# The last norm of a two-block model: squares added during the down projection, output stored tile by tile

**Profiler page.** The page is one execution under the profiler, slowest core; times in us unless marked ns, Lnnn a source line. Parts: engine busy times, 40 slices in busy tenths (PEclk is TensorE's granted clock), DMA queues, the critical chain, the costliest instruction groups (busy, mean ns, idle before and its releaser), DMA issues.

```text
span 3261.5 us, 33519 instructions
## 1 busy us (share of the span) xinstructions
PE 2842.3 (87%) x11182; PEld 1730.2 (53%) x11182; DVE 1926.7 (59%) x4995; ACT 858.1 (26%) x1614; POOL 1221.8 (37%) x855
## 2 busy tenths in 40 slices
PE   8899998777777777777889999999999989999998
PEld 3344443232223222322268764788788867578876
DVE  8755667888888888888644683544022167254411
ACT  4632111111111111111121683222132257322211
POOL 4301334444444444444323231444444433134432
PEclk9999999999999999999989999999999999999999
DMA  3126999999999999999832111223222222122221
GB/s 123 39 78 239 360 354 363 422 421 421 421 421 421 422 420 414 414 418 414 330 123 86 35 61 52 84 96 104 89 85 91 84 82 76 39 84 96 99 90 69
DMA packets 122153, 696.32 MB, mean 213 GB/s; under 512 B 15063, under 2 KB 19303, under 8 KB 56056
## 3 DMA queue, kind: packets, MB, share of 16 engines
q0 software_dynamic: 74352, 543.06, 40.8%
q1 hardware_dynamic: 47176, 150.27, 13.8%
q10 hardware_dynamic: 496, 1.43, 0.2%
HBM read 692.36 MB, written 2.34 MB: 213 GB/s over the span
## 4 chain that ended last, share of the span: by engine, by line
PE 57%; DMA 26%; DVE 8%; ACT 4%; issue 4%; POOL 2%; SPq 0%; DVEq 0%; ACTq 0%; POOLq 0%
PE ps L536 31%; DMA arena<-in_peer_uv,arena 18%; PE ps L678 7%; DMA n<-in_peer_uv,arena 4%; DMA ring<-in_peer_uv,arena 3%; PE ps L413 3%; PE ps L627 3%; PE ps L1170 2%; PE ps L1186 2%; PE ps L1157 2%; PE ps L1751 2%; POOL arena L972 1%; DVE arena L908 1%; ACT arena L1208 1%; PE ps L1690 1%
## 5 line engine op out<-in xcount | busy, mean ns | idle before, releaser
L678 PE MATMUL ps<-arena 128*128 128x512 f32 x1560 | 736.6, 617 | 221.4 <-DVE arena L919 220.5
L433 POOL TENSOR_TENSOR w_lo<-ring,w_hi 128x1024 fp32r<-128x1024 f32 (+1 forms) x176 | 463.3, 2632 | 731.6 <-ACT w_hi L446 731.6
L972 POOL DMA_INDIRECT arena<-in_peer_uv,arena x390 | 419.1, 1075 | 699.2 <-PE ps L678 554.9
L678 PEld LDWEIGHTS ps<-arena 128*128 128x128 f32 x1560 | 290.2, 194 | 658.9 <-DVE arena L919 348.6
L908 DVE CUSTOM_DVE_ANT_0 arena<-arena,sq 128x1024 f32<-128x1024 f32 x390 | 462.5, 1223 | 231.7 <-DMA arena<-in_peer_uv,arena 231.5
L536 PE MATMUL ps<-n_hi,w_hi 128*128 128x512 f32 x1152 | 457.4, 397 | 5.9 <-ACT n_hi L473 5.6
L536 PE MATMUL ps<-n_lo,w_hi 128*128 128x512 f32 x1152 | 454.7, 399 | 4.6 <-DVE n_lo L478 4.5
L536 PE MATMUL ps<-n_hi,w_lo 128*128 128x512 f32 x1152 | 454.1, 394 | 0.0
L446 ACT CAST w_hi<-ring 128x1024 fp32r<-128x1024 f32 (+1 forms) x176 | 194.8, 1107 | 761.4 <-PE ps L536 760.6
L791 ACT ACTIVATE arena<-arena,tok_scale 128x2 f32<-128x2 f32 x256 | 75.5, 295 | 1085.2 <-DVE arena L908 1078.7
L536 PEld LDWEIGHTS ps<-n_lo,w_hi 128*128 128x128 f32 x1152 | 218.8, 190 | 58.6 <-DVE n_lo L478 9.8
(11 more groups left out here) (281 smaller groups left out, 3977.8 us busy)
## 6 DMA issues: line engine op xcount, KB each, us to landing
ring<-in_a_up SPq DMA_DIRECT2D x44, 512.0 KB, 3.3
ring<-in_b_up SPq DMA_DIRECT2D x44, 512.0 KB, 3.2
ring<-in_b_q SPq DMA_DIRECT2D x24, 512.0 KB, 3.3
ring<-in_a_down SPq DMA_DIRECT2D x16, 704.0 KB, 4.0
ring<-in_b_down SPq DMA_DIRECT2D x16, 704.0 KB, 3.9
ring<-in_a_in SPq DMA_DIRECT2D x20, 512.0 KB, 3.3
ring<-in_w_in SPq DMA_DIRECT2D x16, 512.0 KB, 3.3
ring<-in_w_q SPq DMA_DIRECT2D x16, 512.0 KB, 4.0
```

Source lines behind the costliest of these rows:

```text
L433: pool.tensor_tensor(w_lo[:, j % 2, 0:kt * P], ring[:, j, 0:kt * P], w_hi[:, j % 2, 0:kt * P], ALU.subtract).then_inc(split_lo, 1)
L678: mm = pe.matmul(bank(2 * (tt % 2) + q), diag[:, no % DIAGS, r, :], uvrow[p][r][:, D + 512 * q:D + 512 * q + 512], start=slot + r == 0, st ...
L972: pool.indirect_dma_start(uvrow[p][r], None, t["peer_uv"], bass.IndirectOffsetOnAxis(ap=expert_id[:, tt, slot + r:slot + r + 1], axis=0)). ...
```

**Starting point.**

- median of 3 runs: 3261.16 us
- profiled execution, its span: 3263.37 us, 3261.5 us
- TensorE busy: 2842.3 us, 87% of the span
- chain that ended last: PE 57%, DMA 26%, DVE 8%, ACT 4%, issue 4%
- a 512 KB weight unit from HBM (`in_a_up`), issue to landing: 3.3 us
- a 704 KB weight unit from HBM (`in_a_down`), issue to landing: 4.0 us
- ScalarE's rounding of one down-projection unit: 1.37 us, idle 6.11 us before it
- last product of the down projection ends: 3238.38 us

**Task.**

```python
for layer in range(DEPTH_2):
    ...                                     # attention, added to x
    x = x + swiglu(rmsnorm(x, norm_ffn[layer]), ffn_w_up[layer], ffn_w_down[layer])
return rmsnorm(x, final_norm)

def swiglu(h, w_up, w_down):
    a, b = jnp.split(h @ w_up, 2, axis=-1)
    return (jax.nn.silu(a) * b) @ w_down

def rmsnorm(x, g):
    x32 = x.astype(jnp.float32)
    y = x32 * lax.rsqrt(jnp.mean(x32 * x32, axis=-1, keepdims=True) + RMS_EPS)
    return (y * g.astype(jnp.float32)).astype(x.dtype)
```

**Change tried.** The last norm uses the helpers of the earlier norms. ScalarE squares each tile behind its residual addition, between two weight roundings of `b_down` (whose loop is unrolled), and at once scales the tile by its gain into `ns[k]`. VectorE adds the squares to one tile, TensorE makes one product for the mean, and after the reciprocal VectorE multiplies each `ns[k]` by it. Each tile is stored by itself, the even ones by SyncE's queue, the odd ones by ScalarE's.

```diff
-        def norm_squares(act, name, src, ready):
-            for k in range(len(src)):
-                ready(k)
-                act.activation(sq[:, k, :], src[k], ACT.Square).then_inc(sq_ready, 1)
...
-        def norm_mean(pe, name, ones):
-            for k in range(dict(NORMS)[name]):
-                pe.wait_ge(sq_ready, squared[name] + k + 1)
-                mm = pe.matmul(bank(4), ones, sq[:, k, :], start=k == 0, stop=k == dict(NORMS)[name] - 1)
-            mm.then_inc(ms_ready, 1)
...
-            for k in range(len(src)):
-                dve.scalar_tensor_tensor(out=dst[k], in0=src[k], scalar=col(gain, k), in1=rstd[:, :],
-                                         op0=ALU.mult, op1=ALU.mult).then_inc(n_ready, 1)
...
-            act_stage(act, f"{l}_down")
+            if l == "a":
+                act_stage(act, "a_down")
+                return
+
+            def last_norm(i, j):
+                if j % 2:
+                    k = 2 * i + j // 2
+                    residual_ready(act, "b_down")(k)
+                    take_square(act, "fin2", k)
+                    act.activation(ns[k], hs[k], ACT.Copy, scale=col("fin2_g", k)).then_inc(fin_ready, 1)
+
+            act_stage(act, "b_down", first=last_norm, drain=last_norm, unroll=True)
+            take_root(act, "fin2")
...
-            sp.wait_ge(n_ready, NORM_TILES)
-            sp.dma_start(t["out"], n[:, :, :]).then_inc(out_done, 16)
-            sp.wait_ge(out_done, 16)
+            for k in range(0, DK, 2):
+                sp.wait_ge(n_ready, k + 1)
+                sp.dma_start(t["out"][:, k:k + 1, :], n[:, k:k + 1, :]).then_inc(out_done, 16)
+            sp.wait_ge(out_done, 16 * DK)
...
-            norm_mean(pe, "fin2", ones_d)
+            sum_mean(pe, "fin2")
...
-            norm_squares(act, "fin2", hs, residual_ready(act, "b_down"))
-            norm_root(act, "fin2")
+            for k in range(1, DK, 2):
+                act.wait_ge(n_ready, k + 1)
+                act.dma_start(t["out"][:, k:k + 1, :], n[:, k:k + 1, :]).then_inc(out_done, 16)
...
-            add_residual(dve, "b_down")
-            norm_scale(dve, step, "fin2", hs, "fin2_g", ns)
+            for k in range(DK):
+                add_residual(dve, "b_down", [k])
+                if k >= 2:
+                    add_square(dve, "fin2", k - 1)
+            add_square(dve, "fin2", DK - 1)
+            take_rstd(dve, step, "fin2")
+            for k in range(DK):
+                dve.wait_ge(fin_ready, k + 1)
+                dve.tensor_tensor(ns[k], ns[k], rstd[:, :], ALU.mult).then_inc(n_ready, 1)
```

More of the change, by code:

```diff
@@ L103 @@
 NCONST = 6 * P + TOPK + 1
-NORMS = (("fin2", DK),)
-NORM_TILES = sum(x for _, x in NORMS)
 SPLIT = (("a_in", "a_mix"), ("a_up", "a_ffn"), ("a_down", None), ("kv", "kv"), ("b_q", "b_mix"),
@@ L342, in program @@
         gated_ready, hid_hi_ready, hid_ready = sem("gated_ready"), sem("hid_hi_ready"), sem("hid_ready")
-        sq_ready, ms_ready, std_ready, n_ready = sem("sq_ready"), sem("ms_ready"), sem("std_ready"), sem("n_ready")
+        fin_ready, n_ready = sem("fin_ready"), sem("n_ready")
         dve_step, act_step = sem("dve_step"), sem("act_step")
@@ L364, in program @@
         block = ctx.enter_context(nc.Block())
[L367 to L373, removed]
-        def norm_squares(act, name, src, ready):
-            for k in range(len(src)):
-                ready(k)
-                act.activation(sq[:, k, :], src[k], ACT.Square).then_inc(sq_ready, 1)
-        def norm_root(act, name):
-            act.wait_ge(ms_ready, norm_index[name] + 1)
-            act.activation(std[:, :], bank(4), ACT.Sqrt, bias=eps).then_inc(std_ready, 1)
-        def norm_mean(pe, name, ones):
-            for k in range(dict(NORMS)[name]):
-                pe.wait_ge(sq_ready, squared[name] + k + 1)
-                mm = pe.matmul(bank(4), ones, sq[:, k, :], start=k == 0, stop=k == dict(NORMS)[name] - 1)
-            mm.then_inc(ms_ready, 1)
[L391 to L394, removed]
-            for k in range(len(src)):
-                dve.scalar_tensor_tensor(out=dst[k], in0=src[k], scalar=col(gain, k), in1=rstd[:, :],
-                                         op0=ALU.mult, op1=ALU.mult).then_inc(n_ready, 1)
         hs = [h[:, k, :] for k in range(DK)]
@@ L434, in split_rests, with act_stage @@
                                        ALU.subtract).then_inc(split_lo, 1)
-        def act_stage(act, name, feed=(), first=None, drain=None):
+        def act_stage(act, name, feed=(), first=None, drain=None, unroll=False):
             _, units, kt = next(s for s in STREAM if s[0] == name)
@@ L461, in act_stage @@
             body(0, first)
-            with act.Fori(1, rounds - 1) as i:
-                body(i, drain)
+            if unroll:
+                for i in range(1, rounds - 1):
+                    body(i, drain)
+            else:
+                with act.Fori(1, rounds - 1) as i:
+                    body(i, drain)
             body(rounds - 1, drain, last=True)
         GAIN = {"a_mix": in_gain, **{x: vec[:, VEC[x + "_g"]:VEC[x + "_g"] + DK] for x in ("a_ffn", "kv", "b_mix", "b_ffn")}}
-        SQUARES = {"a_mix": 0, "a_ffn": 17, "kv": 25, "b_ffn": 33}
-        ADDS = {"a_mix": 0, "a_ffn": 15, "kv": 22, "b_ffn": 29}
-        MEANS = {"mix": 1, "conv": 2, "lru": 3, "tok": 4, "a_mix": 5, "a_ffn": 7, "kv": 8, "b_ffn": 9}
+        SQUARES = {"a_mix": 0, "a_ffn": 17, "kv": 25, "b_ffn": 33, "fin2": 41}
+        ADDS = {"a_mix": 0, "a_ffn": 15, "kv": 22, "b_ffn": 29, "fin2": 36}
+        MEANS = {"mix": 1, "conv": 2, "lru": 3, "tok": 4, "a_mix": 5, "a_ffn": 7, "kv": 8, "b_ffn": 9, "fin2": 10}
         def split_high(act, name, k):
```

**Estimate beforehand.** TensorE sets the pace until about 3238.4 us, then the tail is a plain sum; root 2.9 us earlier, multiplications 5.39 to 5.1 us, store about 3.6 us less: in all 6.5 us, 3261.16 to 3254.8 us, range 3252.3 to 3258.0.

**After the run.** The edit hardly moved the run time (-0.23%).

The changed kernel takes 3254.82 us (median of 12 runs, 3249.16 to 3259.15); the kernel before, run beside it, takes 3261.60 us (median of 12, 3257.82 to 3266.91). The ratio is 0.9977, 95% interval 0.9968 to 0.9985, so the gain is between 4.9 and 10.4 us of 3261.6.

The account below looks back on a forecast made before the run.

Parts of the forecast that it names:

- the "little" that it took off: At the store: an unsized deduction from the saving of about 3.6 us, before the total of 6.5 us.
- Behind the last product everything is a plain chain: From about 3238.4 us, the down projection's last product, every step waits for the one before; the last 23 us are a sum.
- Squares, additions and scalings hide under the down projection: Seven of eight squares are added while TensorE multiplies; ScalarE's 6 us idle gaps fit a residual wait and two 0.63 us passes.
- One product for the mean: Before the root: two passes, 1.2 or 2.1 us, plus 0.2 to 0.3 us load; root near 3242.4 us, gain 2.9 us.
- The eight multiplications: After the reciprocal: about 5.1 us instead of 5.39, the last ending near 3251.6 us.
- The store: At the end: 256 KB behind the last multiplication, estimated 2.7 us against 6.3 us for 2 MB, saving about 3.6 us.
- The way to a slower end: Output stores of one queue follow each other at 3.9 us each; four from 3247 us end near 3263 us; slower 0.04.

**Why the prediction was right.**

The forecast was 3254.8 us and the measurement 3254.82 us, but the closeness of the two is luck to a microsecond: the gain that was added up, 6.5 us, was 1.2 us smaller than the 7.7 us by which the tail fell, and the runs of the changed kernel differ by 10 us. The sum was loose too: its parts, 2.9 us at the root, 0.3 at the multiplications and 3.6 at the store, are 6.8 us before the "little" that it took off, and 3261.16 less 6.5 is 3254.7, not 3254.8.

The main cause of the gain is the tail behind the last product of the down projection, which fell from 23.1 to 15.4 us, in two nearly equal parts, each shown by putting it back alone. With one 2 MB store instead of eight tile stores the tail was 19.0 us, and the time 3258.74 us. With eight products for the mean instead of one it was again 19.0 us, and the time 3259.84 us. The two make 7.2 us; the other 0.5 us is the size of what the eight scalings became shorter (5.39 to 4.91 us), but with the tile stores in place undoing that alone moved the tail by under 0.1 us.

- **Behind the last product everything is a plain chain.** That was right. In the changed kernel each piece starts within 0.04 us of the end of the one before, from the residual at 3237.33 us to the reciprocal's end at 3244.72 us. For the kernel before, the prediction put the residual ahead of the eight products; there the sixteen passes start right behind the last product, at 3238.38 us, and the residual runs beside them. The sum isn't touched by this, as it took the root's start from the trace.
- **Squares, additions and scalings hide under the down projection.** Right but for one addition: seven of the eight squares were to be added while TensorE still multiplies, and it is six, as the addition of the seventh square runs behind the last product, beside the last square, where it costs nothing. Per tile ScalarE's two passes run within 1.3 us behind a weight rounding of 1.37 us, with 5 us of idle time left before the next. The steps behind the last product, residual, square and one addition, were counted at 2.1 us and took 2.12 us.
- **One product for the mean.** This is the term that was mis-sized. It was taken between 1.2 us and 2.1 us with a weight load of 0.2 to 0.3 us more, so the root was set 4.0 us behind the last product, a gain of 2.9 us. It took 1.14 us in all, and the root started 3.33 us behind, a gain of 3.57 us. TensorE sat idle for 2.15 us before it, and the granted clock stayed at 1.00, which is 2.4 GHz. The 2.1 us came from the three earlier norms of the kernel before: in two of them the product ran at 0.50 (1.2 GHz, 1.91 us for its two passes), in the third at 1.00. Even the low end, 1.2 us and a load, was too long, because passes overlap and their durations can't be added: the sixteen passes of the kernel before last 592 ns each and took 6.88 us together, 0.43 us a pass.
- **The eight multiplications.** Counted at 5.1 us, measured at 4.91 us, against 5.39 us before. The step from there to the end is where the reasoning has a gap: it counted VectorE's time in full. Without ScalarE's early scaling VectorE needed 5.39 us again, and the tail was 15.45 us, the same as with it within 0.1 us. By their rate, 0.68 us a tile, the stores set the pace of the last stretch themselves; that this is the reason is read from the rates and not shown by a run of its own.
- **The store.** A gain of 3.6 us less a little was expected, 3.67 us was measured between last scaling and end (6.7 us before, 3.05 us after). Two sizes of the profile, 6.3 us for 2 MB and 3.3 us for 512 KB, gave 2.7 us for 256 KB with some backlog; it took 2.1 to 2.6 us. The 0.4 us between the last scaling and the end that are not landing stood on both sides and cancelled. That rows of 2 KB make the backlog, as the prediction had it, no run shows. The Trainium skill ("DMA: Bandwidth & Descriptors", section "Anatomy of one DMA — SWDGE (gpsimd) path") gives, for transfers issued by GpSimd, about 2.0 us plus the bytes over 436 GB/s, by which 256 KB would be an estimated 2.6 us and 2 MB 6.8 us. These stores, issued by SyncE and ScalarE, took 2.1 to 2.6 and 6.3 us: at most the page's estimate for the small size, and 0.5 us under it for the large one.
- **The way to a slower end.** It needed the stores of one queue to follow each other, each at its full time from issue to landing, which it set at 3.9 us; no store of the output in 256 KB took over 2.6 us here. With all eight on one queue they were issued within 4.54 us, landed in 2.1 to 2.6 us, and the tail was 15.4 us: they overlap, and the second queue of the change isn't needed.

The gain of 6.8 us in the medians (4.9 to 10.4 by the interval) holds the 7.7 us of the tail. The difference can't be told from the movement of the unchanged code ahead: the last product ended at 3237.31 us in one profile and at 3242.00 us in another, and 3.7 us of that was there when the down projection began.

**What to carry to other kernels.**

Behind the last product every step is a term of a sum, so look there for work that an idle engine can do earlier (five of seven additions under the down projection, and fourteen passes fewer behind it: 3.57 us) and for a transfer that waits for more than its own data (one store in eight pieces: 3.6 us). A term that is shortened ahead of a stream of transfers seems to count only down to the transfers' pace: 0.48 us of VectorE's time were worth under 0.1 us, where each tile took 0.68 us to move. When a gain is smaller than the spread of the runs, measure the stretch that was changed in the trace, from the last common event to the end, and undo the parts one by one.

**What the runs showed of the hardware that was not expected.**

An idle stretch of about 2 us was followed by either level of TensorE's clock. Stretches of the changed kernel, the first the end of the down projection's dense products (length; busy time of PE, of its weight loads PEld, of DVE, ACT, POOL; granted clock, DMA share, GB/s):

```profile
3234.00:3237.30 3.30, 3.29 (x15) 2.40 (x13) 0.00 (x0) 0.00 (x0) 0.00 (x0) 1.00 0.00 0
3237.31:3239.46 2.15, 0.00 (x0) 0.00 (x0) 1.98 (x3) 1.39 (x3) 0.00 (x0) 1.00 0.00 0
3239.47:3240.61 1.14, 1.13 (x2) 0.30 (x2) 0.00 (x0) 1.13 (x1) 0.00 (x0) 1.00 0.00 0
```

Stretches of the kernel before, at the norm ahead of the second feed-forward part, in the same columns:

```profile
2865.80:2867.80 2.00, 0.00 (x0) 0.00 (x0) 2.00 (x2) 0.07 (x1) 1.49 (x1) 1.00 0.00 0
2867.89:2871.70 3.81, 3.81 (x6) 1.93 (x7) 3.26 (x5) 0.00 (x0) 0.00 (x0) 0.50 0.00 0
2871.79:2873.70 1.91, 1.91 (x4) 0.87 (x3) 0.00 (x0) 0.00 (x0) 0.00 (x0) 0.50 0.31 64
```

After 2.15 us without work the product for the mean still had 2.4 GHz and its two passes, weight loads among them, took 1.14 us; in the earlier norm, after a pause of about the same length, TensorE's next products ran at 1.2 GHz, and the two passes for the mean behind them took 1.91 us. What decides between the two levels no run here shows, so the price of such a product behind a pause is a range, here 1.14 to 1.91 us.
